# Scores in 64-row matmuls, squares added in pairs, and small loads issued at the last use of their buffers, in an 8-core decoder trunk

**Trace summary.** One profiled execution on the slowest core, in us unless ns is written; L12 is line 12 of the kernel. 1 busy time (PEld: TensorE's weight loads), 2 busy tenths in 40 slices (PEclk: granted clock), 3 DMA queues, 4 the chain that ended last, 5 costly groups with the idle time before them and its releaser, 6 DMA issues.

```text
span 5195.2 us, 119423 instructions; the slowest of 8 cores (5183.6 to 5195.2 us)
## 1 busy us (share of the span) xinstructions
PE 5079.4 (98%) x44216; PEld 4213.7 (81%) x44216; DVE 2141.9 (41%) x4390; ACT 2497.1 (48%) x5114; POOL 670.8 (13%) x1237
## 2 busy tenths in 40 slices
PE   8999999999999999999999999999999999999998
PEld 6887887878878788788787878878888788887887
DVE  2444325453254422544225443254422644226442
ACT  3466335563355633556335563355633546336472
POOL 1111111111111111111111111111111111111110
PEclk9999999999999999999999999999999999999999
DMA  9787987878878788787997868878688776887867
GB/s 169 117 131 123 146 141 115 133 124 144 140 115 135 120 143 141 119 135 117 173 172 113 135 117 136 137 118 133 112 138 139 118 126 117 138 138 119 132 112 145
DMA packets 272081, 685.42 MB, mean 132 GB/s; under 512 B 111520, under 2 KB 119584, under 8 KB 271328
## 3 DMA queue, kind: packets, MB, share of 16 engines
q0 software_dynamic: 218512, 646.07, 77.3%
q1 hardware_dynamic: 52288, 30.52, 2.7%
q10 hardware_dynamic: 720, 1.21, 0.1%
HBM read 1312.50 MB, written 20.96 MB: 257 GB/s over the span
## 4 chain that ended last, share of the span: by engine, by line
PE 92%; DVE 3%; DMA 3%; issue 1%; ACT 1%; DVEq 0%; POOL 0%; ACTq 0%; POOLq 0%
PE pb L520 92%; DMA w<-win 1%; DVE gx L538 1%; DMA w<-wgu 1%; DVE dg L538 1%; DVE kz L535 1%; ACT Rt L529 0%; ACT L529 0%; DMA w<-wdn 0%; DMA x<-x 0%; DVE sg L544 0%; DVE gxs L535 0%; ACT sg L529 0%; DVE mixT L538 0%; ACT qT L529 0%
## 5 line engine op out<-in xcount | busy, mean ns | idle before, releaser
L520 PE MATMUL pb<-xnF,w 128*128 128x272 bf16 x22528 | 2648.6, 279 | 21.1 <-DVE mixT L538 8.6
L520 PEld LDWEIGHTS pb<-xnF,w 128*128 128x128 bf16 x22528 | 2199.7, 98 | 452.1 <-issue 33.0
L538 DVE TENSOR_TENSOR hT<-sg,pb 128x272 bf16<-128x272 f32 x1408 | 591.2, 436 | 1882.0 <-PE pb L520 1497.8
L520 PE MATMUL pb<-hT,w 128*128 128x272 bf16 x11264 | 1324.8, 279 | 1.2 <-DMA w<-wdn 0.9
L520 PEld LDWEIGHTS pb<-hT,w 128*128 128x128 bf16 x11264 | 1101.8, 98 | 204.5 <-issue 1.8
L529 ACT ACTIVATE sg<-pb 128x272 f32<-128x272 f32 x1472 | 558.4, 396 | 1234.4 <-PE pb L520 1089.6
L162 POOL DMA_DIRECT2D w<-wgu x704 | 372.2, 529 | 2946.3 <-PE pb L520 2911.7
L529 ACT ACT_TABLE_LOAD x409 | 524.7, 1283 | 141.3 <-PE pb L520 127.3
L529 ACT ACTIVATE sqF<-pb 128x272 bf16<-128x272 f32 x512 | 202.1, 395 | 685.5 <-PE pb L520 685.5
L520 PE MATMUL pb<-xnM,w 128*128 128x272 bf16 x2816 | 357.5, 290 | 62.2 <-ACT qT L529 47.2
L520 PEld LDWEIGHTS pb<-xnM,w 128*128 128x128 bf16 x2816 | 283.0, 101 | 130.2 <-issue 69.0
(11 more groups left out here) (103 smaller groups left out, 3127.6 us busy)
## 6 DMA issues: line engine op xcount, KB each, us to landing
w<-wgu POOLq DMA_DIRECT2D x704, 512.0 KB, 6.3
w<-wdn POOLq DMA_DIRECT2D x256, 704.0 KB, 9.1
w<-win POOLq DMA_DIRECT2D x96, 512.0 KB, 10.7
w<-wout POOLq DMA_DIRECT2D x64, 512.0 KB, 6.4
y<-x SPq DMA_DIRECT2D x32, 272.0 KB, 9.5
x<-x SPq DMA_DIRECT2D x28, 272.0 KB, 16.9
kso<-sk SPq DMA_DIRECT2D x4, 960.0 KB, 10.7
vso<-sv SPq DMA_DIRECT2D x4, 960.0 KB, 12.2
```

Source lines behind the costliest of these rows:

```text
L520: op("pe", lambda e: e.matmul(out, lhsT=lhsT, rhs=rhs, start=start, stop=stop, **kw), rd, wr, mark=mark, cost=max(0.026, 0.0035 + free_siz ...
L538: op("dve", lambda e: e.tensor_tensor(out=out, in0=a, in1=b, op=o), rd, wr, nowaw=nowaw, cost=dcost(out))
```

**Timings so far.**

| What | Before |
|---|---|
| time, median of 3 runs | 5198.14 us |
| profiled execution: its own time / span of its slowest core | 5196.95 us / 5195.2 us |
| TensorE matmuls, busy | 5079.4 us (98%) |
| TensorE weight loads, busy (beside the matmuls) | 4213.7 us (81%) |
| VectorE busy | 2141.9 us (41%) |
| ScalarE busy | 2497.1 us (48%) |
| DMA queue of the weights, share of 16 engines | 77.3% |
| granted TensorE clock, cores | 0.994 to 0.996 |

**Reference program.**

```python
def rms_norm(x, g):
    xf = x.astype(jnp.float32)
    y = xf * lax.rsqrt(jnp.mean(xf * xf, axis=-1, keepdims=True) + RMS_EPS)
    return (y * g.astype(jnp.float32)).astype(x.dtype)
...
    # first half-step FFN (macaron)
    h = x + 0.5 * rms_norm(swiglu(rms_norm(x, norm_g[0]), f1g, f1u, f1d), norm_g[1])
    # parallel head groups from one combined projection
    u = rms_norm(h, norm_g[2])
    z = u @ w_in
...
    attn = window_attention(q, k_ext, v_ext, sinks, pos0)
...
    conv = conv_module(g_ext, dw_w, dw_b, ln_g, ln_b, pw_w)
...
    pool = pool_mixer(p_ext, pos0, pool_w, pool_scale)
    mix = jnp.concatenate([attn, conv, pool], axis=-1) @ w_out
    h = h + rms_norm(mix, norm_g[3])
    # second half-step FFN (macaron)
    y = h + 0.5 * rms_norm(swiglu(rms_norm(h, norm_g[4]), f2g, f2u, f2d), norm_g[5])
...
# in window_attention:
    logits = jnp.einsum('bnqkgd,bnskd->bnkgqs', qb.astype(jnp.float32),
                        kb.astype(jnp.float32)) * scale                     # (B,nb,Hkv,G,bq,span)
```

**Patch.** RMS norms: tiles of squares are added in pairs on VectorE in place, and the sum over partitions takes 4 matmuls per block in place of 8. Scores: kz has no zero rows any more; the keys of both key heads stand in one tile, and a score matmul reads 64 rows of keys and of queries, those of the lower or the upper half. The two mask matmuls of a pair come first, then the two score matmuls, into two banks. Small loads: those of the next mixer are issued where this one has used the buffer for the last time, in place of the start of the next mixer; pw and poolw are loaded for the first of the two groups of a layer only. The pooling projection is moved from the end of the mixer's projections to their start (not shown), copies of new keys go from ScalarE to VectorE, those of the samples' queries from VectorE to ScalarE. In the scheduler a task counts as ready if the model says so for up to 1.0 us from now (0.03 before), and an engine may be 0.5 or 1 us behind (1.5 before).

```diff
         for r in rd:
             st = max(st, r.wt)
+            if r.psum:
+                st = max(st, r.rt - 0.06)
         for w in wr:
             st = max(st, w.wt if en != "pe" else 0.0, w.rt)
...
 
+AHEAD = {"act": 0.5, "dve": 1}
+NOW = 1.0
...
         for e in engs:
-            t = max(t, self.M.eng[e] - 1.5)
+            t = max(t, self.M.eng[e] - AHEAD[e])
         return t
...
                 t = self.ready(k.need)
-                key = (0, 0.0, self.rank(k), n) if t <= now + 0.03 else (1, t, self.rank(k), n)
+                key = (0, 0.0, self.rank(k), n) if t <= now + NOW else (1, t, self.rank(k), n)
                 if bkey is None or key < bkey:
...
         qzS = sb("qzS", [P, 8, 32], BF16)
-        kz = sb("kz", [P, 2, NB], BF16)
-        kzh = sb("kzh", [P, L, 2, 128], BF16)
+        kz = sb("kz", [P, NB], BF16)
...
+            def pair(src, regs, d):
+                tt(src[:, d, :], src[:, d, :], src[:, d + 1, :], ALU.add, regs[d:d + 2], [regs[d]])
+
             def stats(src, regs, half):
                 out = []
                 for (b0, bn) in BLK:
                     pb, pr, pi = pa()
-                    for k in range(KC):
-                        mm(pb[:, 0:bn], onesm[:, :], src[:, k, b0:b0 + bn], k == 0, k == KC - 1,
-                           [regs[k], r_const], [pr], k == KC - 1)
+                    for k in range(0, KC, 2):
+                        mm(pb[:, 0:bn], onesm[:, :], src[:, k, b0:b0 + bn], k == 0, k == KC - 2,
+                           [regs[k], r_const], [pr], k == KC - 2)
                     out.append((pb, pr, pi, b0, bn))
                 rs, rr = rot("rstd", rstd, r_rstd)
...
                         act(xn[:, d:d + 2, :], xs[s][:, d:d + 2, :], AF.Square, r_x[s][d:d + 2], squares[d:d + 2])
-                yield (squares, 2, ())
+                        if d:
+                            pair(xn, squares, d - 2)
+                yield (squares[KC - 2:], 0, ("dve",))
+                pair(sqsrc, squares, KC - 2)
+                yield (squares[0:KC:2], 2, ())
                 rs, rr = stats(sqsrc, squares, False)
...
             def g_post(s, l, i, ob, r_ob, sq, r_sq, half, hook):
-                yield (r_sq, 2, ())
+                yield (r_sq[KC - 2:], 0, ("dve",))
+                pair(sq, r_sq, KC - 2)
+                yield (r_sq[0:KC:2], 2, ())
...
+                    if d and d % 2 == 0:
+                        pair(sqF, r_sqF, d - 2)
                     w, rw, ws = wnext(wdn_d[l, wh, d], WSLOT, ("dn", l, wh, d))
...
 
+            def load_kv(lg):
+                if lg is None:
+                    return
+                dma("pool", KsT[:, :, :].rearrange("p s k -> p (s k)"), skT_d[lg[0], lg[1]], [], [r_KsT], d_K)
+                for hi in range(2):
+                    dma("pool", Vs[:, :, hi * 128:hi * 128 + 64], svT_d[lg[0], lg[1], :, :, hi * 64:hi * 64 + 64], [], [r_Vs[hi]], d_V[hi])
+
+            def load_gxs(lg):
+                if lg is None:
+                    return
+                for cc in range(2):
+                    dma("pool", gxs[:, 2 * cc:2 * cc + 2, :, 0:15].rearrange("p h s t -> p (h s) t"), scT_d[lg[0], lg[1], :, 2 * cc:2 * cc + 2].rearrange("p h s t -> p (h s) t"), [], [r_gxs[cc]], d_gs[cc])
+
+            def load_pw(lg):
+                if lg is None or lg[1] % 2:
+                    return
+                dma("pool", pw[:, :, :], pw_d[lg[0]], [], [r_pw], d_pw)
+
+            def load_plw(lg):
+                if lg is None or lg[1] % 2:
+                    return
+                dma("pool", poolw[:, :, :], poolw_d[lg[0]], [], [r_plw], d_plw)
+
             def make_mixer(l, s, g, hk):
+                if s == 0:
+                    nxt = (l, g + 1)
+                elif l < L - 1:
+                    nxt = (l + 1, g - 1)
+                else:
+                    nxt = (0, g + 1) if g < NG - 1 else None
                 first, lastp = (g == 0), (g == NG - 1)
...
 
-                    dma("pool", KsT[:, :, :].rearrange("p s k -> p (s k)"), skT_d[l, g], [], [r_KsT], d_K)
-                    for hi in range(2):
-                        dma("pool", Vs[:, :, hi * 128:hi * 128 + 64], svT_d[l, g, :, :, hi * 64:hi * 64 + 64], [], [r_Vs[hi]], d_V[hi])
-                    for cc in range(2):
-                        dma("pool", gxs[:, 2 * cc:2 * cc + 2, :, 0:15].rearrange("p h s t -> p (h s) t"), scT_d[l, g, :, 2 * cc:2 * cc + 2].rearrange("p h s t -> p (h s) t"), [], [r_gxs[cc]], d_gs[cc])
-                    dma("pool", pw[:, :, :], pw_d[l], [], [r_pw], d_pw)
-                    dma("pool", poolw[:, :, :], poolw_d[l], [], [r_plw], d_plw)
+                    if first and s == 0 and l == 0:
+                        for f_ in (load_kv, load_gxs, load_pw, load_plw):
+                            f_((0, 0))
...
 
                 def t_proj():
+                    yield ([wpeek] + C["xn"], 2, ())
+                    w5, rw5, ws5 = wnext(win_d[l, 5], 2048, ("in", l, 5))
+                    cpy(pu_g[:, :, 0:16], puh[:, l, :, :], [r_puh], [C["pu"]])
+                    for pc in range(2):
+                        if pc:
+                            yield ([], 2, ())
+                        for b in range(2):
...
+                        dma("sp", psn_d[l, g, :, pc], pus[:, pc, :, 16:24], [C[f"pus{pc}"]], [], d_pus)
+                    if lastp:
+                        dma("sp", pp_d[l], pu_g[:, :, 513:528], [C["pu"]], [], d_pp)
+                    else:
+                        cpy(puh[:, l, :, :], pu_g[:, :, 512:528], [C["pu"]], [r_puh])
                     for b in range(2):
                         yield ([] if b else [wpeek] + C["xn"], 1, ())
                         if b == 0:
                             w, rw, ws = wnext(win_d[l, 2], 2048, ("in", l, 2))
                         b0, bn = BLK[b]
                         pk, prk, ik = proj(w, rw, 0, b)
-                        for hi in range(2):
-                            cpy(kz[hi * 64:(hi + 1) * 64, hi, b0:b0 + bn], pk[hi * 64:(hi + 1) * 64, 0:bn], [prk], [r_kz], nowaw=True)
+                        cpy(kz[:, b0:b0 + bn], pk[:, 0:bn], [prk], [r_kz], nowaw=True)
                         if b == 1:
-                            act(stg[:, 0:32], pk[:, 240:272], AF.Copy, [prk], [r_stg[0]])
+                            cpy(stg[:, 0:32], pk[:, 240:272], [prk], [r_stg[0]])
                             dma("sp", ksn_d[l, g], stg[:, 0:32], [r_stg[0]], [], d_stg[0])
                             if lastp:
-                                act(stg[:, 128:256], pk[:, 112:240], AF.Copy, [prk], [r_stg[1]])
+                                cpy(stg[:, 128:256], pk[:, 112:240], [prk], [r_stg[1]])
                                 dma("sp", kp_d[l], stg[:, 128:256], [r_stg[1]], [], d_stg[1])
...
                                     for hi in range(2):
-                                        ts(qzS[hi * 64:(hi + 1) * 64, hi * 4 + c, :], pb[hi * 64:(hi + 1) * 64, 240:272], 0.125, None,
-                                           ALU.mult, None, [pr], [r_qz], nowaw=True)
+                                        act(qzS[hi * 64:(hi + 1) * 64, hi * 4 + c, :], pb[hi * 64:(hi + 1) * 64, 240:272], AF.Copy,
+                                            [pr], [r_qz], nowaw=True, scale=0.125)
                                 pf(ip)
...
                     for hi in range(2):
-                        mm(pS[:, 256 + hi * 128:384 + hi * 128], kz[:, hi, 416:544], qzS[:, hi * 4:hi * 4 + 4, :], False, hi == 1,
+                        mm(pS[:, 256 + hi * 128:384 + hi * 128], kz[:, 416:544], qzS[:, hi * 4:hi * 4 + 4, :], False, hi == 1,
                            [r_kz, r_qz], [prS], hi == 1, True)
                     PT, rPT = rot("PT", PTb, r_PT)
...
                     PTs = {}
-                    for hi in range(2):
-                        for kb in kbs:
-                            pS, prS, iS = pa()
+                    for kb in kbs:
+                        bk = []
+                        for hi in range(2):
+                            bk.append(pa())
                             m0 = (hi * 2 + kb) * 512
-                            mm(pS[:, :], identb[:, :], maskp[:, m0:m0 + 512], True, False, [r_id, r_msp], [prS], False)
+                            mm(bk[hi][0][:, :], identb[:, :], maskp[:, m0:m0 + 512], True, False, [r_id, r_msp], [bk[hi][1]], False)
+                        for hi in range(2):
+                            h0 = hi * 64
                             if j == 0 and kb == 0:
-                                lhs, rk = kzh[:, l, hi, :], r_kzh
+                                lhs, rk = kzh[h0:h0 + 64, l, :], r_kzh
                             else:
                                 k0 = (j - 1 + kb) * P
-                                lhs, rk = kz[:, hi, k0:k0 + P], r_kz
-                            mm(pS[:, :], lhs, qT[:, :, j * P:(j + 1) * P], False, True, [rk, r_qT], [prS], True)
+                                lhs, rk = kz[h0:h0 + 64, k0:k0 + P], r_kz
```

(50 more changed lines are left out.)

**After the run.** The edit saved 3.2% of the run time.

The changed kernel takes 5027.07 us (5026.58 to 5027.48 in 4 runs) against 5195.63 us before (5193.87 to 5198.14 in 3 runs): some 170 us less, ratio 0.9675 with a 95% interval from 0.9656 to 0.9694. The predicted 5060 us with its range of 4995 to 5130 us holds it.

A forecast was written before the change was run, and what follows sets the result against it. The prediction took TensorE, whose matmuls fill 92% of the last-ending chain, as the bound. Squares 98 less 10 for additions, scores 25 and query-copy waits 25 gave 138 us saved, so 5060 us, range 4995 to 5130 us.

The forecast's parts named there:

- Squares in pairs: RMS norms' sums of squares: half the 1536 matmuls go, 97.9 us less, with 10 us charged for 384 VectorE additions.
- Scores as pairs of 64 rows: Score matmuls: two of 64 rows in different array halves may run side by side, worth 25 to 42 us; 25 taken.
- Waits for the query copies: Mixer projections: TensorE waits 47.2 us for ScalarE's qT copies; copying new keys on one engine gives 25 us back.
- Small loads: Loads for the mixer: fewer and earlier ones were counted as zero.
- The strongest way to the other side: Scheduler: 600 choices of tasks ready up to 1 us later idle 0.3 us each, 180 us, 5240 us; slower: chance 0.04.

**Why the prediction was right, and where its terms were not.**

The direction and the size were right: 170 us gained against 138 us forecast, TensorE being the limit. The main cause of the outcome has two halves. The sums of squares need 768 matmuls fewer: with the squares taken one by one again, and the rest of the change kept, the kernel takes 5119.5 us instead of 5027.1 us, 92 us more. The other 78 us are mostly waits of TensorE that are gone (its idle time fell from 115.8 to 58.0 us), and the lower clock that followed them. Most of this hangs on the scheduler's limits, which the prediction took for the danger: put back alone, they cost 140 us. That the sum came so near is partly luck: of its 138 us, the 88 of the squares came as reasoned, the 25 of the scores did not come, and what took their place, the scheduler's limits above all, stood in it at nothing or on the other side.

- *Squares in pairs: 98 us less, 10 us charged for the additions.* The mechanism was right and the net of 88 us was nearly so; 92 us was measured, in one execution. No charge showed: an addition takes 0.44 us, and TensorE waited 0.8 us in all for those of the feed-forward block.

- *Scores as pairs of 64 rows: 25 us.* This step failed. The two matmuls do run side by side, in 0.39 us together, but about 0.1 us is lost at each change between 128 and 64 rows, and a group of two masks and two scores takes 0.85 us against 0.86 us. With 128-row scores put back alone the kernel took 5022.2 us, where the changed kernel with its pairs takes 5027.1 us. The row of the score matmuls halved, 84.8 to 43.7 us, and the time did not move: the sum of a group says nothing of the gaps ahead of and behind it.

- *Waits for the query copies: 25 us of 47.2 us, by copying the keys on one engine.* The waits went, and ScalarE's key copy had stood behind VectorE's, as the prediction read it (9.40 us ahead of the first wait), but the one engine for the keys was not the only cure. With the old projections put back in the changed kernel the time rose by only 9 us: the scheduler's model now knows that the kernel lets two engines read one bank only one after the other, and fills the place with matmuls of the convolution. Either part alone in the kernel before removed the waits for the queries (47.2 us to none), but gained just 20 us (projections) and 11 to 14 us (model), because 28 us of new waits appeared where ScalarE was loading function tables, and the lower clock moved there with them (TensorE busy 5081.7 and 5082.4 us, 5079.4 before). Two causes that cover each other look small when one is taken away.

- *Left out: the lower clock after a wait.* In the trace before, the granted clock was 0.66 over the 5 us after the first wait for a query copy, of 2.93 us. It fell like this behind 11 of the 16 waits, and over these 11 stretches of 7.9 to 8.8 us (granted 0.64 to 0.81) the missing clock adds up to some 22 us. Behind the other five, of 1.5 to 3.2 us, it stayed at 1.00. The same 2816 projection matmuls took 357.5 us there and 331.7 us after the change.

- *Small loads: counted as zero.* Put back to the start of the mixer, the kernel took 5055.9 us at the least, 29 us more, and the spans of four cores showed some 20 us. The 12.8 us of waits for the projections' weights in the trace before were left out of the sum; whether the loads caused just these was not shown, since with the loads put back TensorE waited elsewhere.

- *The strongest way to the other side, the scheduler waiting up to 1 us for a preferred task (180 us lost, 5240 us).* It was the reverse. With the limits of before put back alone the changed kernel took 5167.5 us, 140 us more; waits rose from 39.5 to 116.3 us, 47.7 us of them behind ScalarE's gate function and its table loads. The scheduler's lines alone in the kernel before gained 39 to 42 us and cut the table loads from 409 to 347. These settings keep work off a ScalarE or VectorE that is already behind. Which of the three settings does most was not separated.

The parts do not add up to one sum, and need not. Taken alone or taken back alone, they give 92 us (squares), about 41 us (scheduler alone in the kernel before), 20 to 29 us (loads), 9 us (projections) and nothing (scores): 162 to 171 us, near the 170. That is chance, since some of these are taken alone and some taken back: with the scheduler's limits taken back as well the sum would be 261 to 270 us. But with the other parts present and the limits of before, only 30 us of gain (5197 to 5167) would have been left: less work for TensorE is worth its time only if the order of the instructions still keeps it from waiting. Not run by themselves were the new stopping point in the attention's normalisation, and the moved pooling projection apart from the copies.

**What to carry to other kernels.**

Before a small-row matmul is paired, count what stands between the pairs: one pair between full-row matmuls gained nothing here, since each change of shape cost half of what the second matmul saved. Where the order of instructions is fixed ahead by a model, a wait in the trace is often an error of that model: find what the model took to be free (here an engine that had to wait for another's read of the same bank). Where the model has the cost right, as it has the table loads of ScalarE (1.29 us each in its code, 1.28 us in the traces), look for a limit that lets it place work behind an engine that is late all the same: here 1.5 us before, 0.5 and 1 us after. And count with a slower stretch behind a wait of TensorE of a few us: in the kernel before, 11 of 16 waits of 1.5 to 3.6 us had one, which cost some 22 us beside the 47.2 us of waiting.

**What the runs showed of the hardware that was not expected.**

- A change between matmuls of 128 and of 64 rows cost about 0.1 us each way (0.53 against 0.43 us from the masks' start to the scores', 0.32 against 0.215 us from the pair's start to the next).
- The weights of a 64-row pair between 128-row matmuls were loaded only as the pair started, those of a 128-row pair 0.21 us ahead of it, beside the matmuls before.
- After many waits of TensorE of 2.3 to 3.6 us the granted clock fell to its lower level of 1.2 GHz (0.50 over the whole of 2 us in one stretch read), but not after all: it did so after 11 of 16 in the kernel before, after 10 of 12 of 2.35 us with the corrected model alone, and after all 16 of 2.68 us with the limits of before in the changed kernel. In the changed kernel itself it stayed at 1.00 after waits of 2.65 and 2.19 us.
- An addition of two bfloat16 tiles of 128x544 took 0.44 us on VectorE, that of two float32 tiles of the same shape 0.72 us.
